# Modulation columns straight from the weights, staggered residual loads, and another split of the final sums

### Which function is being tuned?

```python
def reference(x, c, w_ada, b_ada, ...):
    cond = jax.nn.silu(c)
    mod = (cond @ w_ada[l] + b_ada[l])[:, None, :]            # 1024 -> 6 x 1024
    sh1, sc1, gt1, sh2, sc2, gt2 = jnp.split(mod, 6, axis=-1)
    h = rms_norm(x, g_pre_mix[l]) * (1.0 + sc1) + sh1
    ...
    x = x + gt1 * rms_norm(y, g_post_mix[l])
    h = rms_norm(x, g_pre_ffn[l]) * (1.0 + sc2) + sh2
    y = hier_moe(h, w_router_group[l], ...)                   # 32 experts, top 2
    x = x + gt2 * rms_norm(y, g_post_ffn[l])
```

### What does the change do?

Piece 7, 8 and 9 are multiplied with the weights as the stationary operand and one column of the condition as the moving one, so that columns come out at once (`ada_part`); the rows, their saving on ScalarE and the turning into columns are gone, and piece 7 is added inside `ada_columns(3)`, after unit 20 of the projection. Two of the eight residual loads stay ahead of routing; two follow once the first two gathered blocks are turned, and two in each of the first two experts' turns. In the combine the tiles on TensorE are 0, 3, 6, 9, 12, with other groups, order of stores and places of the saves.

```diff
--- before.py
+++ after.py
@@ -143,7 +143,6 @@
         route_in, act_passed = sem("route_in"), sem("act_passed")
         ada_used, ada_summed, ada_cols_done, scale1_ready, mod_ready = (
             sem(n) for n in ("ada_used", "ada_summed", "ada_cols_done", "scale1_ready", "mod_ready"))
-        row_saved = lambda n: (cond_ready, 2 + n)
         mod_step, diag_ready, row_done, bias_ready = (
             sem(n) for n in ("mod_step", "diag_ready", "row_done", "bias_ready"))
         x_in = [sem(f"x_in{i}") for i in range(NT)]
@@ -232,7 +231,7 @@
 
         TILE_WORK = ("y", "r", "l", "ysum", "x1sum", "rin", "ynorm", "x1norm", "logit")
         NEXT_WORK = ("T", "piece", "xsum", "raw", "high", "split", "xnorm", "input", "rest")
-        FIRST_WORK = ("ada", "columns", "rows", "bias", "mods", "gains", "row")
+        FIRST_WORK = ("ada", "columns", "rows", "bias", "mods", "gains")
         LAST_WORK = ("late", "last")
 
         def bank_of(unit, t):
@@ -405,33 +404,19 @@
                         last = nc.tensor.transpose(out[:, j * P:(j + 1) * P], xt_of(t, i)[:, k * P:(k + 1) * P], c.ident[:])
                     last.then_inc(xT_ready, 1)
 
-            def ada_row(outs, p, first, final):
-
-                for r in range(2):
-                    for k in range(4):
-                        last = nc.tensor.matmul(outs[r][0:1, :], cond[:, 4 * (p % 2) + k:4 * (p % 2) + k + 1],
-                                                ada_slot[slot_of(p)][:, k, r * 512:(r + 1) * 512], start=first and k == 0,
-                                                stop=final and k == 3, skip_group_check=True)
-                last.then_inc(ada_used, 1)
-
-            def row_to_column(out, j, first):
-                return nc.tensor.matmul(out[:, j:j + 1], c.grow[0:1, j * P:(j + 1) * P], c.ones[0:1, 0:1], start=first, stop=True,
-                                        skip_group_check=True)
-
-            def late_row():
-                pe.wait_ge(*ada_load(7))
-                ada_row((pS, pO), 7, True, True)
+            def ada_part(out, p, j, first, final):
+
+                for k in range(4):
+                    last = nc.tensor.matmul(out[:, j:j + 1], ada_slot[slot_of(p)][:, k, j * P:(j + 1) * P],
+                                            cond[:, 4 * (p % 2) + k:4 * (p % 2) + k + 1], start=first and k == 0,
+                                            stop=final and k == 3, skip_group_check=True)
+                return last
 
             def ada_columns(m):
 
                 pe.wait_ge(ada_summed, {0: 2, 1: 4, 3: 5, 2: 7, 5: 9}[m])
                 if m == 3:
-                    pe.wait_ge(*row_saved(2))
-                if m == 2:
-                    pe.wait_ge(*row_saved(4))
-                    for j in range(KD):
-                        last = row_to_column(bank[1], j, True)
-                    last.then_inc(ada_cols_done, 1)
+                    pe.wait_ge(*ada_load(7))
                 if m == 5:
                     pe.wait_ge(masked, NB * NT)
                 out = {2: bank[0][:, 0:KD], 5: pS[:, 0:KD]}.get(m, pT[:, m * KD:(m + 1) * KD])
@@ -439,8 +424,13 @@
                     last = nc.tensor.matmul(out[:, j:j + 1], ada_acc[m][:, j * P:(j + 1) * P],
                                             c.ones[:, 0:1], start=True, stop=m != 3, skip_group_check=True)
                     if m == 3:
-                        last = row_to_column(out, j, False)
-                last.then_inc(ada_cols_done, 1)
+                        last = ada_part(out, 7, j, False, True)
+                if m == 3:
+                    last.then_inc(ada_used, 1)
+                    pe.wait_ge(ada_used, 1)
+                    pe.sem_inc(ada_cols_done, 1)
+                else:
+                    last.then_inc(ada_cols_done, 1)
 
             def ada_half(half):
 
@@ -449,7 +439,12 @@
                     for n in range(2):
                         pe.wait_ge(*taken[n])
                 pe.wait_ge(*ada_load(p))
-                ada_row(bank[0:2], p, half == 0, half == 1)
+                for j in range(KD):
+                    last = ada_part(bank[1][:, 0:KD], p, j, half == 0 and j == 0, half == 1)
+                last.then_inc(ada_used, 1)
+                if half == 1:
+                    pe.wait_ge(ada_used, 3)
+                    pe.sem_inc(ada_cols_done, 1)
 
             def piece_half(t, n):
 
@@ -481,8 +476,6 @@
                 for n in range(2 if t > 0 else 0, AU):
                     piece_half(t, n)
                     if t == 0 and n == 17:
-                        late_row()
-                    if t == 0 and n == 20:
                         ada_columns(3)
 
             def y_half(t, w, half):
@@ -723,8 +716,6 @@
                         act.wait_ge(proj_ready, t * AU + n + 1)
                         src = bank[n % 4][:].rearrange("p (a b) -> p a b", a=2)
                         A(v[:, 2 * half:2 * half + 2, j * 256:(j + 1) * 256], src, ACT.Copy).then_inc(v_ready, 1)
-                        if t == 0 and n == 18:
-                            save_row((pS, pO), 1)
                     split_piece(t, 10 + j)
                 for j in range(2):
                     for half in range(2):
@@ -736,13 +727,6 @@
                         A(gs[:, 2 * half:2 * half + 2, j * 256:(j + 1) * 256], src, ACT.Silu).then_inc(g_parts, 1)
                 logs()
 
-            def save_row(rows, uses):
-                act.wait_ge(ada_used, uses)
-                if uses > 1:
-                    act.wait_ge(ada_cols_done, 3)
-                for r in range(2):
-                    A(c.grow[0:1, r * 512:(r + 1) * 512], rows[r][0:1, :], ACT.Copy).then_inc(cond_ready, 1)
-
             def log_forget(t, h):
                 act.wait_ge(ke_ready, t * NH + h + 1)
                 A(ki[:, h], ki[:, h], ACT.Ln).then_inc(logf_ready, 1)
@@ -844,7 +828,7 @@
             ORDER = [("ln", 0), ("xsum", 0), ("xsum", 1), ("ln", 1), ("ln", 2), ("raw", 0), ("end", 0), ("exps", 0), ("xsum", 2),
                      ("raw", 1), ("sq", 0), ("sq", 1), ("sq", 2), ("xsum", 3), ("sq", 3), ("raw", 2), ("exps", 1),
                      ("end", 1), ("raw", 3), ("ln", 3), ("exps", 2), ("end", 2), ("var",), ("ysum", 0), ("exps", 3),
-                     ("end", 3), ("gate",), ("row",), ("key", 0), ("x1sum", 0), ("ysum", 1), ("key", 1), ("rin", 0), ("osq", 0),
+                     ("end", 3), ("gate",), ("key", 0), ("x1sum", 0), ("ysum", 1), ("key", 1), ("rin", 0), ("osq", 0),
                      ("high", 0), ("orstd", 0), ("x1sum", 1), ("key", 2), ("turned", 0), ("rin", 1), ("osq", 1),
                      ("high", 1), ("orstd", 1), ("high", 2), ("split", 0), ("turned", 1), ("ysum", 2), ("x1sum", 2),
                      ("high", 3), ("osq", 2), ("key", 3), ("orstd", 2), ("ysum", 3), ("rin", 2), ("x1sum", 3),
@@ -856,8 +840,6 @@
                         continue
                     if kind in NEXT_WORK:
                         {"xsum": x_sums, "raw": raw_input, "high": high_input, "split": split_piece}[kind](t + 1, *at)
-                    elif kind in FIRST_WORK:
-                        save_row(bank[0:2], 3)
                     else:
                         {"ln": log_forget, "exps": head_exps, "end": end_exp, "sq": squares, "var": variance, "gate": conv_gate,
                          "ysum": y_sums, "x1sum": x1_sums, "rin": router_in, "key": save_keys, "osq": square_outputs,
@@ -1271,7 +1253,7 @@
         for e in range(WSLOTS):
             load_gate_up(sp, ap, c, e, e)
             load_down(sp, ap, c, e, e)
-        load_residual(sp, ap, c, range(NTILES // 2))
+        load_residual(sp, ap, c, range(2))
 
     def route_gpsimd(pool):
         io = lambda out, n, first=0, by=0: nc.gpsimd.iota(out, [[1, n]], base=first, channel_multiplier=by, allow_small_or_imprecise_dtypes=True)
@@ -1565,6 +1547,8 @@
                 gate_up_landed(r + 1, after, turn_after)
             if not known or r + WSLOTS < NE:
                 next_gate_up(r, s)
+            if known and r < 2:
+                load_residual(sp, ap, c, range(2 * r + 4, 2 * r + 6))
             if known and r == WSLOTS - 1:
                 for n in range(WSLOTS - 1):
                     next_down(n, n)
@@ -1576,6 +1560,8 @@
         ROUNDS = NTILES // 2
         gate_up_landed(0, 0, 1)
         down_landed(0, 0, 1)
+        sp.wait_ge(x_turned, 4)
+        load_residual(sp, ap, c, range(2, 4))
         sp.wait_ge(c.routed, 4)
         for s in range(WSLOTS):
             serve(s, s, 1)
@@ -1844,8 +1830,8 @@
 def combine_stage(nc, ap, c, out):
 
     sem = c.sem
-    ON_PE = (0, 1, 4, 7, 10)
-    GROUPS = [(0,), (1,)] + [(i, i + 1) for i in range(2, NTILES, 2)]
+    ON_PE = (0, 3, 6, 9, 12)
+    GROUPS = [(0,)] + [(i, i + 1) for i in range(1, NTILES - 1, 2)] + [(NTILES - 1,)]
     wide = c.wgu[:].rearrange("p s k n -> p (s k n)")
     spare = c.wd[:].rearrange("p s k n -> p (s k n)")
     n_wide = WSLOTS * KD * 2 * FE // D
@@ -1860,8 +1846,8 @@
```

(4 more changed lines are left out.)

### Where does the old version spend its time?

How to read it: one execution, slowest core, us unless ns; L and a number is a source line. 1 busy time by engine, 2 the same in 40 slices (tenths; PEclk the granted TensorE clock), 3 DMA queues, 4 the chain that set the end, 5 groups by cost and what they waited for, 6 DMA issues and landing times. The chain is left out here.

```text
span 1706.9 us, 23689 instructions
## 1 busy us (share of the span) xinstructions
PE 1546.0 (91%) x7341; PEld 1142.0 (67%) x7342; DVE 1233.8 (72%) x1928; ACT 868.7 (51%) x1516; POOL 372.7 (22%) x395
## 2 busy tenths in 40 slices
PE   2699978999999999999999999828999999999974
PEld 2588936688957688956789765516666767667741
DVE  4589766469895579885498973387788877878737
ACT  2322372323374422474324263216788778887846
POOL 1000000100001100001000011014666667665640
PEclk8699886999998999999999999858999999999996
DMA  9342343223333233322332343198999998789959
GB/s 328 121 148 99 100 153 143 70 79 99 100 99 99 79 95 99 124 87 83 100 95 81 118 117 100 74 378 272 334 307 292 315 301 236 199 245 282 283 112 379
DMA packets 200419, 291.24 MB, mean 171 GB/s; under 512 B 10558, under 2 KB 158171, under 8 KB 200346
## 3 DMA queue, kind: packets, MB, share of 16 engines
q1 hardware_dynamic: 170720, 197.15, 34.6%
q0 software_dynamic: 29360, 92.99, 19.8%
q10 hardware_dynamic: 266, 0.14, 0.0%
HBM read 240.42 MB, written 59.26 MB: 176 GB/s over the span
## 5 line engine op out<-in xcount | busy, mean ns | idle before, releaser
L952 DVE SCALAR_TENSOR_TENSOR cv<-u,taps,cv 128x512 f32<-128x512 f32 x480 | 321.7, 744 | 0.1
L1778 DVE TENSOR_TENSOR w_rest<-wgu,w_high 128x1024 fp32r<-128x1024 f32 x192 | 234.2, 1222 | 85.1 <-ACT w_high L1701 82.4
L1701 ACT ACTIVATE w_high<-wgu 128x1024 fp32r x192 | 201.9, 1054 | 96.7 <-PE pgu L1655 83.5
L495 PE MATMUL bank<-wo,yT 128*128 128x512 f32 x512 | 226.1, 598 | 2.5 <-ACT hT L671 2.5
L466 PE MATMUL bank<-hT_high,tiles_operand 128*128 128x512 f32 x512 | 201.1, 393 | 9.8 <-DVE hT_operand L925 8.5
L468 PE MATMUL bank<-hT_high,win_operand 128*128 128x512 f32 x512 | 200.3, 391 | 0.0
L467 PE MATMUL bank<-hT_operand,tiles_operand 128*128 128x512 f32 x512 | 200.2, 391 | 0.0
L495 PEld LDWEIGHTS bank<-wo,yT 128*128 128x128 f32 x512 | 96.4, 191 | 117.8 <-issue 117.8
L1665 PE MATMUL py<-wd,hTe 128*128 x384 | 172.6, 592 | 0.9 <-ACT yb L1728 0.9
L1653 PE MATMUL pgu<-w_high,x_high 128*128 128x512 f32 x384 | 155.3, 404 | 1.0 <-DVE x_rest L1793 1.0
L1654 PE MATMUL pgu<-w_rest,x_high 128*128 128x512 f32 x384 | 150.9, 393 | 0.0
(11 more groups left out here) (363 smaller groups left out, 2764.3 us busy)
## 6 DMA issues: line engine op xcount, KB each, us to landing
win<-w_in_in SPq DMA_DIRECT2D x64, 512.0 KB, 5.1
wgu<-w_gate_in SPq DMA_DIRECT2D x32, 1024.0 KB
wgu<-w_up_in SPq DMA_DIRECT2D x32, 1024.0 KB
wd<-w_down_in SPq DMA_DIRECT2D x32, 1024.0 KB
win<-w_in_in SPq DMA_DIRECT2D x16, 1024.0 KB, 5.0
wo<-w_ada_in POOLq DMA_DIRECT2D x6, 2048.0 KB, 9.3
y_dram<-zeros POOLq DMA_DIRECT2D x17, 512.0 KB, 5.8
tiles<-x_in POOLq DMA_DIRECT2D x16, 512.0 KB, 6.2
```

Of the source, the lines that this page charges most:

```text
L495: last = nc.tensor.matmul(out[:], yT[:, w % 2, k, :], wo[:, k, half * 512:(half + 1) * 512], start=(k == 0), stop=(k == KD - 1))
L952: ins = V.scalar_tensor_tensor(out=cv[:, j], in0=u[:, j, w:w + T], scalar=tap, in1=cv[:, j], op0=ALU.mult, op1=ALU.add)
L1701: A(w_high[:, QK * q:QK * q + QK, :], c.wgu[:, bass.ds(slot, 1), QK * q:QK * q + QK, :].rearrange("p a k n -> p (a k) n"), ACT.Copy).then_ ...
L1778: V.tensor_tensor(w_rest[:, part, :], c.wgu[:, bass.ds(slot, 1), part, :].rearrange("p a k n -> p (a k) n"), w_high[:, part, :].bitcast(F3 ...
```

### How fast was the old version?

| | |
|---|---|
| median of 3 runs | 1707.99 us (1704.59 to 1708.65) |
| the profiled execution: time, span | 1708.65 us, 1706.9 us |
| mean granted TensorE clock | 0.941 |
| busy: PE, PEld, DVE, ACT, POOL | 91%, 67%, 72%, 51%, 22% |

### What was predicted before the run?

TensorE was taken to pace the first token block until about 217 us, then ScalarE, VectorE and TensorE in turn to 275 us, and TensorE the expert loop. Columns +8.5, gather -3.5 and combine 0 gave 1713 us, range 1702 to 1722.

### Did it help?

The edit cost 0.63% of the run time.

The changed kernel takes 1720.57 us (median; 1712.91 to 1724.27) beside 1708.54 us of the kernel before: ratio 1.0063, 95% interval 1.0041 to 1.0085, so slower by 7.0 to 14.5 us. The profiled execution has a span of 1717.9 us, 11.0 us more than the one before.

What follows compares the result with a forecast made beforehand.

Steps and rivals of the forecast that it cites:

- the expert loop is paced by TensorE and should swallow the later loads: Expert loop: TensorE sets the pace, so residual loads moved there should add no time.
- 13 us for each batch of 64 column instructions: Modulation halves: the clock falls about 2 us into each batch; 13 us instead of 7, +6 us per half.
- the forecast's alternative: Modulation: TensorE keeps full clock; late row 3 us cheaper, halves 1.5 us more each; near 1701 us, faster given 0.24.
- The late columns: Modulation: the late row leaves (-7.0 us), the mixed columns grow from 6.4 to about 16.5 us: +3 us.
- The step that the second half sits on the path through the weight load that it releases: Modulation: VectorE sums from 256 to 264 us need that weight load, so the second half's delay is on the path.
- The gather: Routing: six of eight 1 MB residual loads leave the time of the first gather, 7.36 us on the chain: -3.5 us.
- The combine: Combine: new spacing starts VectorE earlier but puts similar waits later: 0.
- +8.5 for the columns: Modulation: halves, late columns and dropped row-to-column matmuls sum to +11.5 us, 3 taken as absorbed by waits: +8.5.

### Why the direction was right and the time in range, and which reasons were not

The kernel became slower by 0.63% (0.41 to 0.85), 1720.57 us beside 1708.54 us; forecast were 1713 us and slower, in a range of 1702 to 1722 us. The change alone was forecast as 5 us and measured as 10.7 us (7.0 to 14.5). The forecast put the whole loss on the modulation columns; in the profiles most of it lies in the expert loop, where the forecast had put nothing.

**Main cause.** Four 1 MB residual loads moved from ahead of routing into the turns of the first two experts, beside the weights of the next experts. The DMA engines were 0.73 to 0.86 busy there between 1150 and 1180 us and 0.93 to 1.08 after it; with the loads they were 1.05 to 1.06 busy from 1160 to 1200 us. With the staggered loads alone the time from the first to the last down product was 485.7 us; it is 485.6 us in the changed kernel, 476.3 us in the kernel before, and 475.9 us with the columns alone. One wait holds the loss: TensorE stands 12.44 us near 1200 us instead of 2.83 us; with the four loads taken out of these turns and put near the end of the loop it was 2.12 us. TensorE waits there for rounded weights, ScalarE for an announcement by SyncE, and SyncE for the down weights of expert 3. These were issued 6.3 us later, since SyncE was held by the loads queued ahead, and landed 3.2 us more slowly. With the four late loads on ScalarE's queue instead, and issued somewhat earlier, the issue came only 2 us later, the landing stayed at 15.37 us, and the wait was 7.73 us. So about half of the wait remains though the loads stand on another queue; how much of the other half is the place on the queue, and how much the earlier issue, is not shown.

The medians do not rank the parts: the staggered loads alone cost 0.43% (0.18 to 0.67), the columns alone 0.44% (0.14 to 0.74). That the loads are the larger part is read from the loop, which is 9.3 and 9.4 us longer in the two profiles with these loads, and no longer in those with the columns alone or the new combine alone.

On the queues, the Trainium skill (page "DMA: Bandwidth & Descriptors", section "Queues, rings and completion order") says that SyncE and ScalarE each own one row of rings, that a ring's descriptors are consumed in order, and that the DMA engines take turns between the rows. The trace agrees as to the shared engines: with the loads on another queue the down weights took as long to land (15.37 beside 15.35 us).

**The step that failed: "the expert loop is paced by TensorE and should swallow the later loads".** Over the whole loop TensorE is busy nearly throughout, but the stretch in question is not like the average. In the kernel before, the down weights of expert 3 were already 12.20 us in landing, and TensorE already waited 2.83 us for what hung on them: there was no slack left. Of seven loads spread singly over the loop, the one at 1225 us was followed by a wait of 4.97 us, near a place where TensorE had already waited 0.79 us in the kernel before; the other six added none of 0.8 us or more, not even where the DMA share was 1.06. Four loads put near the end of the loop, at 1554 and 1564 us, cost more still: 491.2 us from first to last down product, though the kernel before has no wait of 0.7 us or more there.

**The columns: right in sign, too large in the parts.** The forecast took 13 us for each batch of 64 column instructions, on the view that the clock falls early in it. They took 8.70 and 10.03 us, 0.136 and 0.157 us each, beside 7.03 us of the rows. The first batch had a granted clock of 0.85 between 217 and 225 us, so it ran largely at the higher level; the forecast's alternative, 1.5 us more for a half at the full clock, fits it (1.67 us). In the first batch the weight loads were busy as long as the matmuls, 8.00 of 8 us. The Trainium skill (page "TensorE: Matmul & The Clock Gate", section "Back-to-back issue gap") says that in a stream of weight loads and matmuls both set the spacing; the trace agrees, as each of these matmuls moves one column and still takes 0.136 us. The late columns were forecast at +3 us net; there the clock did fall, to 0.50 between 170 and 180 us, but TensorE reached the next step at 217.2 us in both kernels. The step that the second half sits on the path through the weight load that it releases was right: VectorE waited 2.6 us for that load, which ate most of the 3.57 us saved by the turning. In the pair of profiles the columns make 1.7 us by the last modulation columns, and the kernel is 2.3 us later at the placing product ahead of the first gather, not 8.5.

Timed, the columns alone cost 7.5 us, with an interval of 2.4 to 12.6 us: it holds the 8.5 us of the forecast, and its low end is near the 2.3 us. Their profiled execution took 1697.4 us where the median is 1710.23 us, so it can't show where more went. The start of the gain rows, a later step of the same phase, lies between 277.3 and 281.8 us in five profiles with the old modulation (median 281.3) and between 280.3 and 283.8 us in three with the new (median 283.7): 2.4 us, the low end of the interval. The mean granted clock gives a hint for the rest: its median is 0.935 over the ten executions of the columns alone and 0.950 over the 25 of the kernel before. In which stretches that time is lost stays open.

**The gather.** Forecast -3.5 us, measured -0.6 us. The DMA share between 1140 and 1150 us did fall from 1.03 to 0.51, and the turn of the first block came 7.9 instead of 10.0 us after the last placing product. But the next wait took it back: VectorE's weights of the routing and, for the second block, 1.53 us of ScalarE.

**The combine.** Forecast 0, measured 0: 56.7 us from the last down product to the end in both profiles, and a ratio of 0.9997 (0.9970 to 1.0024) with the combine's part alone.

So the sum of the forecast (+8.5 for the columns, -3.5, 0) came within its range by luck rather than by its mechanism: in the profiles its term for the columns is 6 us too large and its gain of the gather 3 us, and a loss that it left out, 9.3 us in the loop, more than makes up for the first. The times alone do not show that the columns' term as a whole was too large.

### What carries over to other kernels?

A loop bound by TensorE on average can have stretches without slack for a further transfer: before one is moved into it, look at the very stretch, at the landing times of the loads issued there, at the waits that already hang on them, and at who announces what behind them. The DMA share by itself was no sure sign here. An ordered queue can add its own cost: a transfer that nobody waits for, placed ahead of one that an engine needs, delays the issue of that one and the announcements behind it. Shortening one wait, as that for the first gather here, is worth only the distance to the next wait.

### What did the runs show of the hardware that was not expected?

- An issue itself can hold SyncE for long: two residual loads (1 MB each) took 8.79 us and the up weights behind them 6.85 us to issue, where the same instruction took 0.53 us at that place in the kernel before. Another queue did not prevent it: with the residual loads issued by ScalarE, one issue of up weights still held SyncE for 6.75 us.
- The granted clock varies between executions of the same instructions: from 30 to 70 us it was 0.53 in five profiles and 1.00 in three, with either form of the modulation. The placing product at the end of the first phases starts between 1118.9 and 1132.6 us in the five profiles with the old modulation, and that spread does not follow this one stretch (1132.6 us is among those with 1.00); what makes it was not found. A cost of 2 or 3 us there can't be read from one pair of profiles.
